# Delta rule in two phases: all triangles first, their 32x32 blocks inverted by VectorE one block a partition, then joins of 64 and 128 with the states

**Profiler page.** The page is one execution under the profiler, slowest core; times in us unless marked ns, Lnnn a source line. Parts: engine busy times, 40 slices in busy tenths (PEclk is TensorE's granted clock), DMA queues, the critical chain, the costliest instruction groups (busy, mean ns, idle before and its releaser), DMA issues. The chain is left out here.

```text
span 2630.4 us, 36422 instructions
## 1 busy us (share of the span) xinstructions
PE 2512.1 (96%) x14769; PEld 2122.9 (81%) x14769; DVE 1670.2 (63%) x2709; ACT 991.1 (38%) x1368; POOL 177.5 (7%) x189
## 2 busy tenths in 40 slices
PE   8998899999999999989999999999989998989998
PEld 3887788888888888866679989977778886767787
DVE  5887697577677775544446756737967775354735
ACT  5235555422212232345434323325542224344633
POOL 0111011000000000011000000001610000000000
PEclk9999999999999999999999999999999999999999
DMA  6650012233343333221023444322210001212232
GB/s 262 197 165 17 25 33 89 80 90 95 112 148 117 98 104 103 68 71 49 0 73 124 135 147 126 119 73 87 76 63 17 17 9 48 97 52 69 77 107 89
DMA packets 64456, 232.25 MB, mean 88 GB/s; under 512 B 7073, under 2 KB 11809, under 8 KB 63778
## 3 DMA queue, kind: packets, MB, share of 16 engines
q1 hardware_dynamic: 48994, 173.82, 20.2%
q0 software_dynamic: 15296, 56.11, 6.8%
HBM read 227.02 MB, written 2.10 MB: 87 GB/s over the span
## 5 line engine op out<-in xcount | busy, mean ns | idle before, releaser
L397 DVE TENSOR_TENSOR w_lo<-w_raw,w_hi 128x1024 fp32r<-128x1024 f32 (+2 forms) x253 | 323.0, 1277 | 314.9 <-ACT w_hi L339 310.0
L339 ACT ACTIVATE w_hi<-w_raw 128x1024 fp32r<-128x1024 f32 (+4 forms) x284 | 298.1, 1050 | 256.2 <-PE late_acc L487 93.4
L487 PE MATMUL mid_acc<-mid_h_hi,w_hi 128*128 128x258 f32 x832 | 279.4, 336 | 1.5 <-DVE mid_od_fq L655 1.0
L487 PE MATMUL mid_acc<-mid_h_hi,w_lo 128*128 128x258 f32 x832 | 279.0, 335 | 0.0
L487 PE MATMUL mid_acc<-mid_h_lo,w_hi 128*128 128x258 f32 x832 | 277.1, 333 | 0.0
L487 PE MATMUL late_acc<-late_h_hi,w_hi 128*128 128x258 f32 x704 | 199.3, 283 | 0.0
L487 PE MATMUL late_acc<-late_h_hi,w_lo 128*128 128x258 f32 x704 | 198.4, 282 | 0.0
L487 PE MATMUL late_acc<-late_h_lo,w_hi 128*128 128x258 f32 x704 | 197.7, 281 | 0.0
L487 PEld LDWEIGHTS mid_acc<-mid_h_hi,w_hi 128*128 128x128 f32 x832 | 157.3, 189 | 19.3 <-issue 2.4
L487 PEld LDWEIGHTS mid_acc<-mid_h_lo,w_hi 128*128 128x128 f32 x832 | 157.5, 189 | 18.6 <-issue 1.2
L487 PEld LDWEIGHTS mid_acc<-mid_h_hi,w_lo 128*128 128x128 f32 x832 | 156.9, 189 | 16.1
(11 more groups left out here) (548 smaller groups left out, 6172.1 us busy)
## 6 DMA issues: line engine op xcount, KB each, us to landing
w_raw<-in_up SPq DMA_DIRECT2D x88, 512.0 KB, 3.6
mid_side_raw<-in_ada_t POOLq DMA_DIRECT2D x48, 512.0 KB, 3.9
w_raw<-in_down SPq DMA_DIRECT2D x32, 704.0 KB, 4.0
qvz_side_raw<-in_ada_t POOLq DMA_DIRECT2D x32, 512.0 KB, 4.5
w_raw<-in_dn_qkv SPq DMA_DIRECT2D x25, 512.0 KB, 3.2
late_side_raw<-in_ada_t POOLq DMA_DIRECT2D x24, 512.0 KB, 4.0
w_raw<-in_da SPq DMA_DIRECT2D x18, 512.0 KB, 3.2
w_raw<-in_ev_qvz SPq DMA_DIRECT2D x16, 512.0 KB, 4.3
```

The source lines that it names most:

```text
L339: nc.scalar.activation(K.whi[:, g % 2, 0:width], K.raw[:, g % 2, 0:width], ACT.Copy).then_inc(K.hi_done, 1)
L397: nc.vector.tensor_tensor(K.wlo[:, g % 2, 0:width], K.raw[:, g % 2, 0:width], K.whi[:, g % 2, 0:width].bitcast(F32), ALU.subtract).then_in ...
L487: last = nc.tensor.matmul(self.acc[i % len(self.acc)][:, at:at + width], left[:, j, cols], right[k][:, moving:moving + width], start=((i, ...
```

**Old kernel.**

| | us |
|---|---|
| median of 3 runs | 2634.0 |
| the profiled execution | 2632.3 |
| its span | 2630.4 |
| PE busy | 2512.1 (96%) |
| DVE busy | 1670.2 (63%) |
| ACT busy | 991.1 (38%) |
| POOL busy | 177.5 (7%) |
| stage of the delta rule | 1938 to 2206 of the span |
| a weight transfer of 512 KB issued by POOL, issue to landing | 3.9 |

**Computes.**

```python
def gated_delta_rule(q, k, v, g, beta):        # per head and chunk
    gc = jnp.cumsum(g, axis=-1)
    decay = jnp.exp(jnp.where(causal, gc[..., :, None] - gc[..., None, :], -jnp.inf))
    k_beta, v_beta = k * beta[..., None], v * beta[..., None]
    lmat = jnp.where(strict, jnp.einsum('bnhcd,bnhed->bnhce', k_beta, k) * decay, 0.0)
    t_inv = inverse of (eye + lmat)            # unit lower triangular
    u = t_inv @ v_beta
    w = t_inv @ (k_beta * exp(gc))
    a_qk = (q @ k.T) * decay
    def step(state, xs):                       # over the chunks, in order
        v_new = u_c - w_c @ state
        o_c = q_dec @ state + a_c @ v_new
        state = state * gl + k_dec.T @ v_new
```

**Modification.** The seven levels become an inversion of 32x32 blocks and two levels. First, for all eight halves, the triangles are made, turned and kept in `lowt`. GpSimd's queue stores the 128 diagonal blocks of 32x32 in DRAM (8 transfers in rows of 128 bytes) and loads them back with one block in each partition (2 transfers of 4 KB a partition). VectorE inverts all blocks at once in 31 steps of two operations. GpSimd's queue stores the result (1 transfer) and loads it back over the diagonal blocks of `lowt` (8 transfers). Then the halves run through the levels 64 and 128, each between pieces of the half before it, which end with its state. Of the flow's 72 turns, 8 stand in the first phase, 46 in the inversion and the other 18 at its end.

```diff
-JOINS = (2, 4, 8, 16, 32, 64, 128)
+BLOCK = 32
+JOINS = (64, 128)
...
-        def in_order(begin, product_in, change, finish):
+        def in_order(own_pieces):
...
+            at("columns", 0, 0)
+            for m in range(HALVES):
+                at("columns", m + 1, 0)
+                at("key_products", m)
+                yield 0.9
+                at("low_decays", m)
+                at("low_exp", m)
+                yield 0.9
+                at("low_made", m)
+                at("low_turn", m - 1)
+                at("low_out", m - 1)
+                yield 0.5
...
+            at("rows", 0)
+            at("columns", 0, 1)
+            yield from begin(0)
...
+            for step in range(BLOCK - 1):
+                at("solve", 0, step)
+                yield 0.7
+            for m in range(HALVES + 1):
+                if m == 0:
+                    at("xt_in", 0)
+                    at("x_in", 0)
+                    at("part5", 0)
+                at("product5", m)
+                at("xl5", m)
+                yield 0.9
+                at("old_state", m - 1)
+                at("values_less", m - 1)
+                yield 0.9
+                if m > 0:
+                    at("values_turn", m)
+                    at("values", m)
+                    at("attn_decays", m)
+                    at("attn_exp", m)
+                yield 1.3
+                at("part6", m)
+                at("change5", m)
+                at("x5", m)
+                at("t5", m)
+                yield 1.8
+                if m > 0:
+                    at("grow_decays", m)
+                    at("grow_exp", m)
+                yield 0.9
+                at("new_values", m - 1)
+                at("values_out", m - 1)
+                if m > 0:
+                    at("mask_attn", m)
+                yield 0.9
+                at("product6", m)
+                at("xl6", m)
+                yield 0.9
+                if m > 0:
+                    at("queries", m)
+                    at("weigh_attn", m)
+                    at("weigh_queries", m)
+                yield 0.9
+                if m > 0:
+                    at("keys_turn", m)
+                    at("keys", m)
+                at("xt_in", m + 1)
+                yield 0.5
+                at("change6", m)
+                at("t6", m)
+                yield 0.9
+                at("x_in", m + 1)
+                at("part5", m + 1)
+                at("read_out", m - 1)
+                at("out", m - 1)
+                yield 1.8
+                at("update", m - 1)
+                at("state", m - 1)
...
+        with_low, with_solve = 8, 46
+        slots = (even(with_low, 3.0, made_low) + even(with_solve, made_low, found)
+                 + even(flow.slots - with_low - with_solve, found, found + 0.01))
...
+            @block.gpsimd
+            def _(pool):
+                half = HALVES * GH // 2
+                for e in range(2):
+                    for G in range(NG):
+                        pool.wait_ge(lowt_out[G], (e + 1) * TURNS // 2)
+                    heads = slice(e * half, (e + 1) * half)
+                    for b in range(NB):
+                        rows = slice(b * BLOCK, (b + 1) * BLOCK)
+                        pool.dma_start(out_blocks[heads, b].rearrange("g i j -> i g j"),
+                                       lowt[rows, heads, rows]).then_inc(exported, 16)
+                for e in range(2):
+                    pool.wait_ge(exported, 2 * 16 * NB)
+                    heads = slice(e * half, (e + 1) * half)
+                    pool.dma_start(b_in[e * half * NB:(e + 1) * half * NB],
+                                   out_blocks[heads].rearrange("g b i j -> (g b) i j")).then_inc(gathered, 16)
+                pool.wait_ge(solved, 2 * (BLOCK - 1))
+                pool.dma_start(in_blocks.rearrange("g b i j -> (g b) i j"), b_out).then_inc(spilled, 16)
+                pool.wait_ge(spilled, 16)
+                for heads, signal in ((slice(0, NG * GH), returned0), (slice(NG * GH, HALVES * GH), returned1)):
+                    for b in range(NB):
+                        rows = slice(b * BLOCK, (b + 1) * BLOCK)
+                        pool.dma_start(lowt[rows, heads, rows],
+                                       in_blocks[heads, b].rearrange("g i j -> i g j")).then_inc(signal, 16)
...
+                def xt_ins(G, s):
...
+                    for b in range(NB):
+                        cols = slice(b * BLOCK, (b + 1) * BLOCK)
+                        last = nc.scalar.activation(v3(XT[:, G, :])[:, :, cols], turned_low(G, s)[:, :, cols],
+                                                    ACT.Identity, scale=own[b])
+                    last.then_inc(xt_in[G], 1)
...
+                def solve(G, s, j):
+                    if j == 0:
+                        dve.wait_ge(cleared, 2)
+                        dve.wait_ge(gathered, 32)
+                    else:
+                        dve.wait_ge(solved, 2 * j)
+                    shape = [P, j + 1, BLOCK - 1 - j]
+                    product = outer[:, 0:shape[1] * shape[2]].rearrange("p (r t) -> p r t", t=shape[2])
+                    nc.vector.tensor_tensor(product, b_out[:, 0:j + 1, j].unsqueeze(2).to_broadcast(shape),
+                                            b_in[:, j, j + 1:BLOCK].unsqueeze(1).to_broadcast(shape),
+                                            ALU.mult).then_inc(solved, 1)
+                    dve.wait_ge(solved, 2 * j + 1)
+                    nc.vector.tensor_tensor(b_out[:, 0:j + 1, j + 1:BLOCK], b_out[:, 0:j + 1, j + 1:BLOCK], product,
+                                            ALU.subtract).then_inc(solved, 1)
```

More of the change, by code:

```diff
@@ L3 @@
 from contextlib import ExitStack
+import itertools
 F32 = mybir.dt.float32
@@ L2898, in sb @@
             return c.enter_context(nc.sbuf_tensor("dr_" + n, shape, F32))
-        joins = sb("joins", [P, NL, P])
         upto, after, upto_scaled = cst[:, 0, :], cst[:, 1, :], cst[:, 2, :]
-        S = [[sb(f"{n}{G}", [P, W]) for G in range(NG)] for n in
-             ("low", "attn", "grow", "lowt", "part", "x", "xt", "kend", "state")]
-        low, attn, grow, lowt, part, X, XT, kend, state = S
+        join = [joins[:, n * P:(n + 1) * P] for n in range(2)]
+        own = [joins[:, 2 * P + b:2 * P + b + 1] for b in range(NB)]
+        lowt = sb("lowt", [P, HALVES * GH, P])
+        low, attn, part, X, XT, kend, state = (
+            sb(n, [P, NG, W]) for n in ("low", "attn", "part", "x", "xt", "kend", "state"))
+        grow = sb("grow", [P, W])
         XL = low
+        b_in, b_out = (t[:, :, :].rearrange("p g (r t) -> p (g r) t", t=BLOCK) for t in (part, XT))
+        outer = X[:, 0, :]
+        out_blocks = nc.dram_tensor("dr_out_blocks", (HALVES * GH, NB, BLOCK, BLOCK), F32, kind="Internal").ap()
+        in_blocks = nc.dram_tensor("dr_in_blocks", (HALVES * GH, NB, BLOCK, BLOCK), F32, kind="Internal").ap()
         g_rows = [spare[:, 0:GH, G * P:(G + 1) * P] for G in range(NG)]
@@ L2910, in delta_rule @@
         bcol = sb("bcol", [P, TURNS, H])
-        shared = c.enter_context(nc.psum_tensor("dr_bank3", [P, 512], F32))
-        bank = [[c.enter_context(nc.psum_tensor(f"dr_bank{n}{G}", [P, 512], F32)) for n in range(3)] + [shared]
+        shared = c.enter_context(nc.psum_tensor("dr_bank3", [P, 512], F32))[:, :]
+        bank = [[c.enter_context(nc.psum_tensor(f"dr_bank{n}{G}", [P, 512], F32))[:, :] for n in range(3)]
                 for G in range(NG)]
         flow = make_flow(c, [c.enter_context(nc.psum_tensor("dr_acc", [P, LAT], F32))])
-        each = ("turn_done rows_in after_in xt1 xt_first x_turned "
-                "part_done mask_q qd_done fullA emptyA fullB emptyB fullC emptyC fullD emptyD").split()
@@ L2917, in delta_rule @@
[L2917 to L2930, removed]
+        loaded, sums_done, ecol_done, bcol_done, exported, gathered, cleared, solved, spilled, returned0, returned1 = (
+            K.signals("dr", "loaded sums_done ecol_done bcol_done exported gathered cleared solved spilled returned0 "
+                      "returned1"))
@@ new lines, in by_group @@
+        def by_group(names):
+            made = K.signals("dr", " ".join(f"{n}{G}" for n in names.split() for G in range(NG)))
+            return [made[NG * m:NG * (m + 1)] for m in range(len(made) // NG)]
+        after_in, kk_full, low_full, low_exp, low_made, lowt_full, lowt_out = by_group(
+            "after_in kk_full low_full low_exp low_made lowt_full lowt_out")
+        xt_in, x_in, part_in, p5_full, xl5_out, x5_full, t5_full, x5_done, t5_done, p6_full, xl6_out, t6_full, xt_done = (
+            by_group("xt_in x_in part_in p5_full xl5_out x5_full t5_full x5_done t5_done p6_full xl6_out t6_full xt_done"))
@@ L2945, in one, with turned_low @@
             return qkv[:, part_ * H + G * GH + h, s * CHUNK:(s + 1) * CHUNK]
+        def turned_low(G, s):
+            at = (s * NG + G) * GH
+            return lowt[:, at:at + GH, :]
```

(236 more changed lines are left out.)

235 lines of the change are left out of this document (105 added, 130 removed).

**After the run.** Run time went down by 2.5%.

| | before | after |
|---|---|---|
| median, us | 2634.35 (4 runs, 2632.9 to 2638.85) | 2568.94 (4 runs, 2567.55 to 2570.75) |
| span of the profiled execution, us | 2630.4 | 2566.1 |
| PE busy, us | 2512.1 | 2450.9 |
| DVE busy, us | 1670.2 | 1617.6 |
| instructions on PE | 14769 | 14257 |

The ratio is 0.9749, with a 95% interval of 0.9734 to 0.9763: 65.4 us less. The prediction was 2573 us in a range of 2556 to 2602.

A forecast was written before the change was run, and what follows sets the result against it. TensorE was taken to bound the delta rule stage. Start 3, triangles 25, middle 52, joins and states 114 and drain 6 give 200, plus 7 for waits and clock; 268 to 207 is 61 us less: 2573 us, range 2556 to 2602.

The forecast's parts named there:

- TensorE bounds the stage, a group of four costs 0.9 us, 58 us less.: Delta rule stage: TensorE is the limit; dropping levels 4 to 32 takes its work from 178 to 120 us.
- The middle takes 52 us.: Between triangles and joins: blocks to DRAM and back, inversion, weight splits, copies and one transpose take 52 us.
- The transfers: In the middle: export, gather, spill and return, four in a row twice at 3.9 us each, taken as 20 us.
- The inversion with its weight splits: In the middle, on VectorE: 21 us for the solve and 7 for the weight splits woven in.
- its 62 operations alone: In the inversion: 62 VectorE operations over 10,912 columns together take 21 us.
- TensorE has about 45 us of weight pieces and first-half products to fill the middle, so little stands idle.: In the middle: about 45 us of other TensorE work fills the 52 us, leaving little idle time.
- About 1.5 us of waits in each half of joins and states.: In each of eight halves: about 1.5 us of waits beside 12.7 us of TensorE work, 114 us in all.
- The way to a slower kernel: In the middle: transfers of 128-byte pieces take over 80 us instead of 20, TensorE idle; about 2640 us; slower 0.05.
- the start: At the beginning of the delta rule stage: 3 us.
- the triangles: Stage's first phase, ahead of the middle: 25 us, from 8 x 2.4 and 6 of weight pieces.
- The joins, states and drain: Behind the middle: eight halves of joins and states take 114 us, the drain 6.
- The 7 us that the forecast added for waits and clock: Over the whole stage: 7 us on top of 200 for waits and a lower clock after an idle stretch.

**Why the prediction was right, with some steps wrong.**

The kernel went from 2634.35 to 2568.94 us, 65.4 us less, where 61 were forecast. The main cause is TensorE's work: the levels of 4 to 32 tokens are gone from the inverse, eight groups of four float32 products in each of eight halves. With the same number of products issued again in the new kernel, it took 2623.15 us, so about 54 of the 65.4 us are this work.

Point by point:

- "TensorE bounds the stage, a group of four costs 0.9 us, 58 us less." Right. TensorE's busy time in the stage fell by 63.5 us (238.21 to 174.67). Of the 15 groups and three turns of a half, the 13 groups and two turns of the joins and states take 12.58 us, at 0.893 us a group and 0.43 a turn.
- "The middle takes 52 us." This is the way of the blocks to DRAM and back with their inversion between. Right in sum and nearly in its terms: 52.2 us from the first matmul behind the triangles (1973.3) to the first product of the joins (2025.5). The transfers, 20 forecast, took 19.5: 12.0 for export and gather and 7.5 for spill and return. They were sized at 3.9 us for one transfer, which fits single ones less well: 2.2 us an export of 64 KB, 5.5 a gather of 256 KB. The inversion with its weight splits, 28 forecast, took 28.4; its 62 operations alone, 21 forecast, were busy for 21.2.
- "TensorE has about 45 us of weight pieces and first-half products to fill the middle, so little stands idle." Wrong. The work is there, but ten of its pieces, 6.9 us, stand behind the first product in the program order, and TensorE takes its work in order. It was busy for 36.8 of the 52.2 us and stood idle for 10.2 us in one stretch; then it ran at the lower clock (0.51 of full from 2025.49 to 2029.00 us; a group took 2.07 us instead of 1.06). With these pieces put ahead of that product the kernel took 2561.2 us, 7.7 less. With the inversion's 30 last steps left out it took 2552.96, 16.0 less, of which the trace finds 11.8 in the stage: that is what the inversion costs, of 28 us of its own.
- "About 1.5 us of waits in each half of joins and states." Too many. From 2057 to 2132 us TensorE was busy for all 75 us; a steady half takes 12.58 us where 12.7 and 1.5 were forecast, and six halves are steady.
- The way to a slower kernel, transfers in rows of 128 bytes that take over 80 us: did not happen. No row of the kernel before gives the 80 us. A transfer of 64 KB in such rows landed in 2.2 us, and all transfers together took 19.5.

The total came out close because misses cancelled, and that is partly luck. Counted from the end of the matmuls ahead of the stage to the first one behind it, the start took 6.0 us instead of 3 (TensorE waited 4.7 us there for the masks' transfer), the triangles 26.7 instead of 25, and the middle 52.2 instead of 52. The joins, states and drain took 115.8 instead of 120: the six steady halves 10 us less than forecast, the rest 6 us more, as the ten pieces of 6.9 us and most of the slow clock lie there. The 7 us that the forecast added for waits and clock were not needed beside this. The middle had been counted with its full length, so the idle time inside it did not lengthen the sum; it shows in the ten pieces that ran behind it.

What the order gives beside the work depends on what it is measured against, since the parts do not add independently. With the work put back, the new kernel is 10.3 us faster than the old one. With the four levels left out of the old order and no inversion at all, the old kernel took 2585.02 us, 48.4 less than before and 16.1 more than the change, though it does without the inversion and the way through DRAM. Its TensorE stood idle for 41.8 of 222 us of its stage, most of it in waits for VectorE's new values, `low` and state and for ScalarE's copies. The new order with 30 of 31 inversion steps left out took 2552.96 us, with as many matmuls, so without the inversion the two orders are 32 us apart. The change puts the triangles of all halves first and weaves each half's joins with the states of the one before, with independent pieces between any two dependent ones, and in the six steady halves TensorE never waits. So removing the levels gave 48.4 us in the old order as it was spread here, and the new order is what brought 65.4 with the inversion paid. How far a better spreading would bring the old order is open.

**What to carry to other kernels.**

Where one engine is busy for nine tenths of a stage, count its instructions by what one costs from start to start: by that count 58 us were forecast here, and putting the products back brought back 54. Work moved to another engine is free only as long as the first has something to do that stands ahead of the wait in its own program; look at which side of the wait the independent pieces lie on, since here ten of them on the wrong side cost 7.7 us. When a long dependent chain is shortened, look at what its pieces had kept apart: with four levels left out of the old order and its pieces spread anew in one way, 48 of 57 us were gained, and the waits of TensorE grew from 29.8 to 41.8 us.

**What the runs showed of the hardware.**

- After 10.2 us without work TensorE's next group took 2.07 us instead of 1.06. With ten weight pieces put into that wait, 3.17 us stayed idle before the first product, and the next three groups were at the lower level too (2.08, 2.07, 1.86 us), then 1.06. So most of the 7.7 us that were gained there came from the wait, and little from a better clock.
- The length of the last wait alone does not tell the clock. The first product of the second half comes after 2.04 us of waiting in both kernels: it took 2.08 us in the changed one and 1.16 with the ten pieces moved.
- VectorE's short dependent operations cost their own time and about 0.03 us more: 0.42 us for 256 columns, and the next starts 0.45 after (2000.92 and 2001.37 us). 62 of them, on 128 blocks at once, were busy for 21.2 us, less than the 57 us that the four levels cost TensorE.
